# Row scale of the RMS norms by a VectorE step, a GpSimd seed and one Newton step, with other constants in the list scheduler

### Which function is being tuned?

```python
def rms_norm(x, g):
    y = x * lax.rsqrt(jnp.mean(x * x, axis=-1, keepdims=True) + EPS)
    return y * g

h = rms_norm(x, mix_norm_g)                      # x (2, 8192, 1024) float32
lru_x, lru_gate, conf_a, conf_b = split(h @ w_in)        # 4 x 512
lru_x = causal_dwconv(lru_x, lru_conv_w, lru_conv_b)     # 4 taps
y_lru = rg_lru(lru_x, ...) * gelu(lru_gate)      # linear recurrence over all positions
c = causal_dwconv(conf_a * sigmoid(conf_b), ...)         # 31 taps
c = silu(layer_norm(c))
x = x + concat([y_lru, c]) @ w_out

q = rms_norm(x, xa_norm_g) @ w_q                 # cross-attention, 4 heads of 256
k, v = split(rms_norm(mem, mem_norm_g) @ w_kv)   # 256 memory tokens
x = x + attention(q, k, v) @ w_o

g, u = split(rms_norm(x, ffn_norm_g) @ w_up)     # 3072 each
x = x + (gelu(causal_dwconv(g, ...)) * u) @ w_down
return rms_norm(x, final_norm_g)
```

### What does the change do?

The row scale is now made in five steps: VectorE computes sum/D + eps into a buffer of its own, GpSimd takes its power of -0.5 as a seed, and three small VectorE operations make one Newton step of it. The intermediate values have their own buffers and keys; in the last norm also one key for each of four columns, while the final scale keeps the single key "rs". Three numbers of the scheduler change: SLACK, the window, and the assumed rate of GpSimd's transfers. The sizes, the matmuls and the transfers stay what they were.

```diff
--- before.py
+++ after.py
@@ -33,7 +33,7 @@
 class KB:
 
     NS = {"sp": 8, "pool": 16}
-    SLACK = 150.0
+    SLACK = 0.0
     ENG = ("pe", "act", "dve", "pool", "sp")
 
     def __init__(self, nc, es):
@@ -95,7 +95,7 @@
         self.prole[role] = k + 1
         return pool[k % len(pool)]
 
-    def finalize(self, window=96):
+    def finalize(self, window=56):
         ops = self.ops
         nph = self.phase + 1
         finish = [None] * len(ops)
@@ -210,7 +210,7 @@
                     self._dops[n].append(i)
                     pos[i] = (self.dsem[n][slot], val, name)
                     issue = 100.0 if n == "sp" else 900.0
-                    tdat = o["nbytes"] / (BW if n == "sp" else 95.0)
+                    tdat = o["nbytes"] / (BW if n == "sp" else 220.0)
                     pstart = max(st + issue, pipe_free[0])
                     pipe_free[0] = pstart + tdat
                     finish[i] = pstart + tdat + 1800.0
@@ -289,6 +289,9 @@
         BD = sb("BD", [128, 1024], BF16)
         ss = sb("ss", [128, 8])
         rs = sb("rs", [128, 8])
+        rnv = sb("rnv", [128, 8])
+        rseed = sb("rseed", [128, 8])
+        rtmp = sb("rtmp", [128, 8])
         junk = sb("junk", [128, D], BF16)
         xsb = [sb("xsb%d" % i, [128, D], BF16) for i in range(4)]
 
@@ -406,10 +409,16 @@
                                                               accum_out=ss[0:n, i:i + 1]),
                     (xkey,), ("ss%d" % i, "junk"), cost=1170.0)
             sskeys = tuple("ss%d" % i for i in range(nt))
-            pool(lambda h: h.tensor_scalar(out=rs[:, 0:nt], in0=ss[:, 0:nt], scalar1=1.0 / D, scalar2=EPS,
-                                           op0=ALU.mult, op1=ALU.add), sskeys, ("rs",), cost=200.0)
-            pool(lambda h: h.tensor_tensor(out=rs[:, 0:nt], in0=rs[:, 0:nt], in1=neghT[:, 0:nt], op=ALU.pow),
-                 ("rs", "neghT"), ("rs",), cost=200.0 + 170.0 * nt)
+            dve(lambda h: h.tensor_scalar(out=rnv[:, 0:nt], in0=ss[:, 0:nt], scalar1=1.0 / D, scalar2=EPS,
+                                          op0=ALU.mult, op1=ALU.add), sskeys, ("rv",), cost=TINY)
+            pool(lambda h: h.tensor_tensor(out=rseed[:, 0:nt], in0=rnv[:, 0:nt], in1=neghT[:, 0:nt], op=ALU.pow),
+                 ("rv", "neghT"), ("r0",), cost=200.0 + 170.0 * nt)
+            dve(lambda h: h.tensor_tensor(out=rtmp[:, 0:nt], in0=rseed[:, 0:nt], in1=rseed[:, 0:nt], op=ALU.mult),
+                ("r0",), ("rt",), cost=TINY)
+            dve(lambda h: h.scalar_tensor_tensor(out=rtmp[:, 0:nt], in0=rtmp[:, 0:nt], scalar=-0.5, in1=rnv[:, 0:nt],
+                                                 op0=ALU.mult, op1=ALU.mult), ("rt", "rv"), ("rt",), cost=TINY)
+            dve(lambda h: h.scalar_tensor_tensor(out=rs[:, 0:nt], in0=rtmp[:, 0:nt], scalar=1.5, in1=rseed[:, 0:nt],
+                                                 op0=ALU.add, op1=ALU.mult), ("rt", "r0"), ("rs",), cost=TINY)
             r = 0
             offs = []
             for i, (xap, xkey, n) in enumerate(src_tiles):
@@ -943,12 +952,21 @@
                         act(lambda h, slot=slot, c4=c4: h.activation(out=junk[:, :], in_=X[:, slot, :], func=AF.Square,
                                                                      accum_out=ss[:, c4:c4 + 1]),
                             ("X%d" % slot,), ("ss%d" % c4, "junk"), cost=1170.0)
-                        pool(lambda h, c4=c4: h.tensor_scalar(out=rs[:, c4:c4 + 1], in0=ss[:, c4:c4 + 1],
-                                                              scalar1=1.0 / D, scalar2=EPS, op0=ALU.mult, op1=ALU.add),
-                             ("ss%d" % c4,), ("rs",), cost=200.0)
-                        pool(lambda h, c4=c4: h.tensor_tensor(out=rs[:, c4:c4 + 1], in0=rs[:, c4:c4 + 1],
-                                                              in1=neghT[:, 0:1], op=ALU.pow), ("rs", "neghT"), ("rs",),
-                             cost=400.0)
+                        dve(lambda h, c4=c4: h.tensor_scalar(out=rnv[:, c4:c4 + 1], in0=ss[:, c4:c4 + 1],
+                                                             scalar1=1.0 / D, scalar2=EPS, op0=ALU.mult, op1=ALU.add),
+                            ("ss%d" % c4,), ("rv%d" % c4,), cost=TINY)
+                        pool(lambda h, c4=c4: h.tensor_tensor(out=rseed[:, c4:c4 + 1], in0=rnv[:, c4:c4 + 1],
+                                                              in1=neghT[:, 0:1], op=ALU.pow), ("rv%d" % c4, "neghT"),
+                             ("r0%d" % c4,), cost=400.0)
+                        dve(lambda h, c4=c4: h.tensor_tensor(out=rtmp[:, c4:c4 + 1], in0=rseed[:, c4:c4 + 1],
+                                                             in1=rseed[:, c4:c4 + 1], op=ALU.mult),
+                            ("r0%d" % c4,), ("rt%d" % c4,), cost=TINY)
+                        dve(lambda h, c4=c4: h.scalar_tensor_tensor(
+                            out=rtmp[:, c4:c4 + 1], in0=rtmp[:, c4:c4 + 1], scalar=-0.5, in1=rnv[:, c4:c4 + 1],
+                            op0=ALU.mult, op1=ALU.mult), ("rt%d" % c4, "rv%d" % c4), ("rt%d" % c4,), cost=TINY)
+                        dve(lambda h, c4=c4: h.scalar_tensor_tensor(
+                            out=rs[:, c4:c4 + 1], in0=rtmp[:, c4:c4 + 1], scalar=1.5, in1=rseed[:, c4:c4 + 1],
+                            op0=ALU.add, op1=ALU.mult), ("rt%d" % c4, "r0%d" % c4), ("rs",), cost=TINY)
                         dve(lambda h, slot=slot, c4=c4, f_=f_: h.scalar_tensor_tensor(
                             out=f_, in0=f_, scalar=rs[:, c4:c4 + 1], in1=gf[:, :],
                             op0=ALU.mult, op1=ALU.mult), (fk, "rs", "gf"), (fk,), cost=1125.0)
```

### What did one profiled run look like?

The page is one execution under the profiler, slowest core; times in us unless marked ns, Lnnn a source line. Parts: engine busy times, 40 slices in busy tenths (PEclk is TensorE's granted clock), DMA queues, the critical chain, the costliest instruction groups (busy, mean ns, idle before and its releaser), DMA issues.

```text
span 1603.4 us, 21416 instructions; the slowest of 8 cores (1600.4 to 1603.5 us)
## 1 busy us (share of the span) xinstructions
PE 1300.0 (81%) x6624; PEld 592.5 (37%) x6624; DVE 903.6 (56%) x1761; ACT 771.9 (48%) x1217; POOL 144.9 (9%) x262
## 2 busy tenths in 40 slices
PE   0585785866487887999845999839999999999996
PEld 0332232322333333444313444334444444444442
DVE  3247576577755447154432343336776667677787
ACT  3257677877765541232218432285343333343354
POOL 4110111110100014000001000020000000000011
PEclk9886797877599999999976999959999999999998
DMA  9924234320300034400114200050041323222013
GB/s 164 138 33 57 27 53 53 47 27 7 54 14 1 0 53 139 75 1 1 53 27 66 41 0 1 0 80 14 1 59 22 43 37 46 35 40 40 1 79 132
DMA packets 39135, 70.61 MB, mean 44 GB/s; under 512 B 2512, under 2 KB 16976, under 8 KB 39024
## 3 DMA queue, kind: packets, MB, share of 16 engines
q0 software_dynamic: 33792, 50.60, 22.3%
q1 hardware_dynamic: 5232, 18.64, 3.4%
HBM read 111.44 MB, written 8.39 MB: 75 GB/s over the span
## 4 chain that ended last, share of the span: by engine, by line
PE 68%; ACT 12%; issue 8%; DVE 7%; DMA 4%; POOL 1%; ACTq 0%; DVEq 0%; POOLq 0%
PE ps L460 66%; DMA WS<-w_kv 3%; ACT junk L405 2%; PE ps L446 1%; ACT hT L384 1%; DVE X L616 1%; ACT X L607 1%; ACT X L590 1%; DVE hT L389 1%; ACT xsb L433 1%; DVE X L613 1%; PE ps L586 1%; DMA WS<-w_o 1%; PE ps L583 1%; ACT WS L593 1%
## 5 line engine op out<-in xcount | busy, mean ns | idle before, releaser
L460 PE MATMUL ps<-h3T,WS 128*128 128x512 bf16 (+1 forms) x1728 | 348.8, 358 | 2.0 <-DVE h3T L389 2.0
L460 PE MATMUL ps<-hT,WS 128*128 128x512 bf16 (+2 forms) x1024 | 226.2, 375 | 39.4 <-ACT X L628 24.1
L460 PEld LDWEIGHTS ps<-h3T,WS 128*128 128x128 bf16 x1728 | 155.9, 98 | 185.2 <-issue 4.2
L460 PE MATMUL ps<-WS,hid 128*128 128x512 bf16 x768 | 177.3, 379 | 1.5 <-DVE X L933 0.9
L446 PE MATMUL ps<-ident,xsb 128*128 128x128 bf16 (+1 forms) x808 | 78.5, 261 | 114.2 <-ACT xsb L433 32.9
L460 PEld LDWEIGHTS ps<-hT,WS 128*128 128x128 bf16 x1024 | 93.0, 103 | 160.8 <-issue 77.2
L933 DVE TENSOR_TENSOR X<-ps,X 128x512 f32<-128x512 f32 x192 | 130.3, 688 | 34.5 <-PE ps L460 31.1
L896 DVE SCALAR_TENSOR_TENSOR acc<-graw,pvs,acc 128x512 f32<-128x512 f32 x192 | 138.5, 747 | 12.8 <-ACT acc L892 9.9
L405 ACT ACTIVATE junk<-X 128x1024 bf16<-128x1024 bf16 (+3 forms) x99 | 104.1, 1052 | 54.4 <-DVE X L837 18.3
L460 PE MATMUL ps<-WS 128*128 128x512 bf16 (+1 forms) x620 | 115.3, 345 | 8.6 <-DVE WS L668 5.6
L892 ACT ACTIVATE acc<-graw,pvs 128x512 f32<-128x512 f32 x96 | 76.9, 813 | 93.1 <-DVE hid L909 84.0
(11 more groups left out here) (152 smaller groups left out, 1637.0 us busy)
## 6 DMA issues: line engine op xcount, KB each, us to landing
X<-xall POOLq DMA_DIRECT2D x63, 256.0 KB, 6.6
WS<-w_up POOLq DMA_DIRECT2D x24, 512.0 KB, 6.5
X<-xall SPq DMA_DIRECT2D x16, 512.0 KB, 9.5
y<-X SPq DMA_DIRECT2D x16, 512.0 KB, 2.7
WS<-w_down POOLq DMA_DIRECT2D x6, 1024.0 KB, 10.0
WS<-w_kv POOLq DMA_DIRECT2D x4, 1024.0 KB, 26.0
WS<-w_in POOLq DMA_DIRECT2D x4, 512.0 KB, 19.7
WS<-w_in POOLq DMA_DIRECT2D x2, 1024.0 KB, 30.1
```

Of the source, the lines that this page charges most:

```text
L460: ins = h.matmul(out_ap, l, r, start=(i == 0), stop=(i == nn - 1))
```

### How fast was the old version?

| What | Value |
|---|---|
| median of three runs | 1605.86 us |
| profiled execution, its time | 1605.15 us |
| its span, slowest core | 1603.4 us (cores 1600.4 to 1603.5) |
| TensorE (PE) busy | 1300.0 us, 81% |
| VectorE (DVE) busy | 903.6 us, 56% |
| ScalarE (ACT) busy | 771.9 us, 48% |
| GpSimd (POOL) busy | 144.9 us, 9% |

### What was expected?

The prediction took TensorE's 162 us of holes before feed-forward as the stake, with nothing to gain in feed-forward. From 1605.9 us, -2 for the tail, +5 for other norm chains and -11 for reordering gave 1598 us, range 1578 to 1620.

### Faster or slower?

Run time went down by 1.6%.

The changed kernel takes 1580.8 us; the kernel before took 1606.5 us beside it. The ratio is 0.9835, with a 95% interval of 0.9825 to 0.9846: 26 us less. The profiled execution took 1580.84 us with a span of 1579.3 us (cores 1573.2 to 1579.3).

What follows compares the result with a forecast made beforehand.

Steps and rivals of the forecast that it cites:

- 3 us of loss: Norm edit, all norm chains: -2 us in the tail and +5 us in the 28 other chains.
- The direction: Whole kernel: faster by over 0.2% at chance 0.57, within 0.2% at 0.13, slower at 0.30.
- the place: Nothing can help in feed-forward, TensorE busy for all 410 us; the change can act in 162 us of holes in 60:720.
- The reordering: Engine streams as ordered by the three constants: a gain of about 11 us, 7% of TensorE's holes, as an estimate.
- The window: Scheduler: later issue of far-off work in a smaller window lets the near chain through; part of the 11 us gain.
- The tail: Last norm: separate keys take out up to 2.5 us, three refinement steps add at most 1.0 us; net about -2 us.
- The false wait of GpSimd for the last reader: Norm chain: with one shared key GpSimd could not begin the next row scale until the old one's last reader was done.
- The other norm chains: The 28 chains before the last: 1.0 us more in each, a few us back from separate keys; net +5 us.
- The share exposed: In the 28 other chains, one in three shows its added 1.0 us: +9 us before what separate keys give back.

### Why was the prediction wrong?

**The main cause.** The three constants of the scheduler, by the order of the streams that they make it write, take about 50 us off: the kernel before with only these constants took 1553 and 1558 us, beside 1606. The norm edit takes 25 us of that back, so that 1580.8 us are left. Alone, with the old constants, the norm edit changed nothing (ratio 1.0003, 0.9986 to 1.0020). The prediction had 11 us of gain and 3 us of loss: both terms were far too small. That they err in opposite ways is why the time still came within 17 us of the forecast; this is luck.

**What was right.** The direction, and the place: nothing came from the feed-forward stage, and the gain lies mostly in TensorE's holes in the projection and attention stages. Its busy time in projection and recurrence stayed (418.5 and 417.7 us) while the stage shrank from 624.7 to 605.3 us; of the 13 us in attention 6 are shorter busy time.

**The reordering was sized at 11 us and is worth about 50.** This is the step that failed most. The number was a share of the holes and came from no row. A row of the kernel before did show the fault: GpSimd's norm step waited 36.7 us for ScalarE's squares at 112 us, though the last of the rows that they square had been asked for at 73 us, and a load lands in a median 6.6 us. The scheduler had put the squares late, because at its assumed 95 bytes per ns it took the data for late: it reckoned that this norm step starts at 183 us. With only the assumed rate raised to 220 it reckoned 86 us, the chip reached that tile's step at 82 us, 11 us after its last loads were issued in place of 40, and the kernel took 1580.5 us (ratio 0.9835, 0.9820 to 0.9851), with all of the gain in that stage. The prediction named all three constants, but gave a reason for the window alone and the rate no part.

**The window.** That a shorter window would let near work through was the right mechanism. With only the window cut to 56 the kernel took 1588.2 us (ratio 0.9910, 0.9879 to 0.9941): attention fell from 214.6 to 204.0 us, where the norms of the last tiles no longer stood ahead of near work, and TensorE did 295 matmuls in 42 us in place of 234, at a granted clock of 0.91 in place of 0.73. At 14 us by the ratio, 18 by the medians, that alone is more than the 11 us foreseen for all three.

**The tail was to shrink by 2 us and grew.** The false wait of GpSimd for the last reader was real and is gone, but what replaced it is nearly as long: the last two multiplies of the last norm start 2.35 us apart in place of 2.57. And the new steps lie on VectorE, which also makes the last sums: from the first feed-forward matmul to the end takes 525.0 us, 518.8 before. The prediction counted the steps only at the very end of the chain, not in the stream of the engine that they moved to.

**The other norm chains were put at +5 us.** Together with the tail that made +3 us for the edit; measured on top of the new constants it is 23 us of span. Its size for one chain was right: three small steps were put at 1.0 us at most, and a slot of the last norm became 0.91 us longer. The share exposed was not. With every stream held in the order written for the new constants alone, the kernel with the norm edit took 1581.1 us. It lost 14.5 us from the first feed-forward matmul to the end, most of it in the 16 slots of the last norm, and 4.8 us in projection and recurrence. In the changed kernel, with the order that the scheduler wrote around the new steps, it lost 4.6 and 18.5 us there. If the instructions as such cost 5 us in projection there too, the other 14 came with the different order; this is an estimate, and no run parts the two. That both orders end within 1 us of each other has no cause that these runs show.

The Trainium skill, "Perfetto Trace Analysis", section Optimizing Scalar/DVE Operations, puts the fixed part of a VectorE instruction on SBUF at about 60 ns of engine time and the profiled latency at about twice that. The trace agrees roughly: 0.15 to 0.16 us for an operation on one element per partition. The dependent steps start 0.27 us apart, so the steps cost more in a chain than their durations say.

**What stays open.** SLACK was not run alone: the rate alone gave 26 us and the window alone 14 to 18, which leaves 6 to 10 of the 50 us for SLACK and for what the constants do together. What each constant gives depends on the others: the changed kernel with the rate back at 95 lost 8 us, where the rate alone had gained 26. And part of each gain belongs to one order: an assumed rate of 300 alone gained 9 us less than 220.

### What carries over to other kernels?

Where a program writes the order of the streams, compare its reckoned times with the trace: if it takes data to be far later than the chip delivers it, consumers stand late in the stream, and the sign of it is an engine waiting on another for work whose input landed long before. Price a small step that is moved or added on the engine that it lands on, with the time from one dependent start to the next (0.27 us here), and times the number of places where a stream must stop for it. And change such constants and the code apart: here the code took back 25 of the 50 us that the constants gave, which the change as a whole did not show.

### What was not expected of the hardware?

A small VectorE operation on one element per partition took 0.15 to 0.16 us, GpSimd's on the same data 0.19 us: moving it saves nearly nothing, and three such dependent steps took 0.80 us from the first start to the multiply's. What costs is the dependence: with the streams in a fixed order a small copy that did not need the small operation before it started 0.07 us behind it (1509.26 and 1509.33), where a dependent one starts 0.27 us behind. The granted clock in the first 42 us of attention's matmuls went from 0.73 to 0.91 by the order of the streams alone, with 295 matmuls done in place of 234.
